# Triangular inverse with its mask in the eviction and two blocks of lookahead, and a compression MLP with stationary inputs, in a decoder step

## The edit

It edits several stages of the middle part, and one constant of the dense ones.

- `halves` cuts 544 columns into 272 and 272 everywhere.
- Gates: the weights are the stationary operand (128 columns are loaded, of which 32 count), 272 columns of activations stream, three passes for all tokens; the 32 x 544 result is copied out and transposed to token-major in five pieces.
- Inverse: the unmasked matrix is the stationary operand of the first product, and VectorE applies the level's mask while it copies the product out of PSUM, in place of ScalarE's copy. At level 0 the first product is taken with the identity, X and XT are set from masks (`paired`), and there is no second product. First products run two blocks ahead, with four buffers. The sample's two levels are masked in the same way.
- Compression: per row offset the rows are stationary (twice 128 sample windows, once 67 prompt windows with `pe`, step of 16 tokens) and the 256 columns of `w1` stream. VectorE copies the result, TensorE transposes it back. The values' `w2` product is made for 128 sample windows at a time. The bias turn, and the key part after the first layer, stand between pieces of the first layer.
- Transfers: the sample states are loaded after the last prompt block, and go to another place, conv tails are stored early, the key rows and half of `w1` are loaded while the sample's delta rule runs, the rest after the states are stored; the bias table goes to SyncE's queue.
- Attention over compressed rows: all four groups at once, scores of hidden windows set to a large negative number beforehand. In the sample attention, the compressed probabilities are spread by a mask so that two matmuls take the place of sixteen.

```diff
-            return x[:, 0:256], x[:, 256:NT]
+            return x[:, 0:HN], x[:, HN:NT]
...
+            e.wait_ge(tails_out, 32)
+            e.dma_start(S_smp, A["state_gdn"]).then_inc(st_in, 16)
+            e.dma_start(O["gdn_sp"], W["S"]).then_inc(sp_out, 16)
...
+            e.wait_ge(kv_out, 16)
+            cached_rows(0)
+            first_layer(0)
+            e.dma_start(flip, A["flip"]).then_inc(flip_in, 16)
...
+            e.wait_ge(sp_out, 16)
+            first_layer(1)
+            e.dma_start(w2, A["w2c"]).then_inc(w2_in, 16)
+            e.wait_ge(gdn_stored, 16)
+            src = bass.AP(table_dram.tensor, 0, [[1, P], [TAB, QH], [1, 512]])
+            e.wait_ge(t_out, 16)
+            e.dma_start(bfull, src).then_inc(bf_in, 16)
+            cached_rows(1)
+            for p in (2, 3):
+                e.wait_ge(units, U_CMP + 2 * p - 2)
+                first_layer(p)
...
+            for k in range(KC):
+                wh, wl = (w[0][:, 32 * k:32 * k + P] for w in (whi, wlo))
+                for q, (w, x) in enumerate(((wh, xhi), (wh, xlo), (wl, xhi))):
+                    start, stop = k + q == 0, k == KC - 1 and q == 2
+                    lo, hi = halves(x[:, k])
+                    mm(bank(4, HN), w, lo, start, stop)
+                    last = mm(bank(5, NT - HN), w, hi, start, stop)
+            last.then_inc(gates_mm, 1)
+            e.wait_ge(gates_row, 1)
...
             def first_product(m):
                 s, t = LEVELS[m]
-                e.wait_ge(l_ct, m + 1)
                 if m == 0:
                     e.wait_ge(r_low, 4)
                 if m >= 4:
                     e.wait_ge(l_x, m - 3)
-                if m >= 2:
-                    e.wait_ge(l_t1c, m - 1)
                 for h in range(GH):
-                    last = mm(out(m % 2, h, P), heads(CT[m % 2])[:, h], heads(of("X", t))[:, h])
+                    x = ident if s == 0 else heads(of("X", t))[:, h]
+                    last = mm(out(m % 4, h, P), heads(of("nl", t))[:, h], x)
                 last.then_inc(l_t1p, 1)
             def second_product(m):
                 s, t = LEVELS[m]
                 e.wait_ge(l_t1c, m + 1)
-                if m >= 3:
-                    e.wait_ge(l_x, m - 2)
-                b = 2 + 2 * (m % 3)
-                first, xt = heads(T1[m % 2]), heads(of("XT", t))
+                if m >= 6:
+                    e.wait_ge(l_x, m - 1)
+                b = 4 + 2 * (m % 2)
+                first, xt = heads(T1[m % 4]), heads(of("XT", t))
                 if s < LV - 1:
                     for h in range(GH):
                         mm(out(b, h, P), xt[:, h], first[:, h])
                     last = mm(out(b + 1, h, P), first[:, h], xt[:, h])
                 last.then_inc(l_t2, 1)
-            first_product(0)
-            for m in range(len(LEVELS)):
-                if m + 1 < len(LEVELS):
-                    first_product(m + 1)
+            for m in range(6):
+                first_product(m)
+            for m in range(4, len(LEVELS)):
+                if m + 2 < len(LEVELS):
+                    first_product(m + 2)
                 second_product(m)
...
+                for jj in range(lo, hi):
+                    j = 16 * jh + jj
+                    w = w1p[jh][:, jj]
+                    for c in range(2):
+                        x = segs[k][:, 2048 * c + j:2048 * c + j + CS * (P - 1) + 1:CS]
+                        mm(bank(3 * k + c, 256).rearrange("p (c n) -> p c n", c=2), x, w, j == 0, j == CB - 1)
+                    x = rows_p[k][:, j:j + CS * (WP - 1) + 1:CS]
+                    last = mm(bank(3 * k + 2, 256, WP).rearrange("p (c n) -> p c n", c=2), x, w, j == 0, j == CB - 1)
+                if hi == 16:
+                    last.then_inc(units, 2)
...
+            first_layer(0, 0)
+            first_layer(0, 1)
...
+            e.wait_ge(bf_in, 16)
+            e.wait_ge(flip_in, 16)
+            for h in range(4):
+                last = mm(bank(3 + h), flip[:, 0:P], bfull[:, h])
+            last.then_inc(turned_pe, 1)
+            e.wait_ge(cn_c, 1)
+            for h in range(4, QH):
+                last = mm(bank((7, 0, 1, 2)[h - 4]), flip[:, 0:P], bfull[:, h])
+            last.then_inc(turned_pe, 1)
+            e.wait_ge(turned, 1)
+            e.wait_ge(rows_in[1], 16 * 17)
+            first_layer(1, 0)
+            e.wait_ge(turned, 2)
+            e.wait_ge(bs_in, 16 * REP)
+            e.wait_ge(fp_in, 1)
+            for r in range(4):
+                for g in range(G):
+                    last = mm(ps[32 * r:32 * r + 32, 1024:1024 + KEYS], fpad[:, 16 - 16 * g:48 - 16 * g], biasS[:, g], g == 0, g == G - 1)
+            last.then_inc(turned_pe, 1)
+            hidden_turned(0)
+            first_layer(1, 1, 0, 8)
...
-            for m in range(len(LEVELS)):
-                e.wait_ge(l_t1p, m + 1)
-                if m >= 2:
-                    e.wait_ge(l_t2, m - 1)
-                e.activation(W[T1[m % 2]], bank(m % 2), ACT.Copy).then_inc(l_t1c, 1)
...
-                e.tensor_copy(heads(of("X", t), n, n), idb)
-                return e.tensor_copy(heads(of("XT", t), n, n), idb)
+                last = e.tensor_tensor(qk, qk, mtri, ALU.mult)
+                if t == 4:
+                    e.tensor_copy(heads("X", n, n), idb)
+                    last = e.tensor_copy(heads("XT", n, n), idb)
+                return last
...
             def masked(m):
                 s, t = LEVELS[m]
-                if m >= 2:
-                    e.wait_ge(l_t1p, m - 1)
-                e.tensor_tensor(heads(CT[m % 2]), heads(of("nl", t)), level_mask(s, P), ALU.mult).then_inc(l_ct, 1)
-            e.wait_ge(r_low, 4)
-            masked(0)
-            for m in range(len(LEVELS)):
+                e.wait_ge(l_t1p, m + 1)
+                e.tensor_tensor(heads(T1[m % 4] if s else of("X", t)), b3(m % 4, P), level_mask(s, P), ALU.mult).then_inc(l_t1c, 1)
+            def paired(m):
+                t = LEVELS[m][1]
+                pairs = cst[:, C_PAIR:C_PAIR + P].unsqueeze(1).broadcast_to([P, GH, P])
+                link(e.tensor_tensor(heads(of("XT", t)), heads(of("nl", t)), pairs, ALU.mult))
+                e.wait_ge(l_t1c, m + 1)
+                both = XX[t].rearrange("p (h i) -> p h i", i=P)
+                e.tensor_tensor(both, both, ident.unsqueeze(1).broadcast_to([P, 2 * GH, P]), ALU.add).then_inc(l_x, 1)
+            def added(m):
                 s, t = LEVELS[m]
-                if m + 1 < len(LEVELS):
-                    masked(m + 1)
-                e.wait_ge(l_t2, m + 1)
-                if m >= 4:
-                    e.wait_ge(l_x, m - 3)
-                b = 512 * (2 + 2 * (m % 3))
+                e.wait_ge(l_t2, m - 3)
+                b = 512 * (4 + 2 * (m % 2))
                 x, y = (XX[t], ps[:, b:b + 1024]) if s < LV - 1 else (W[of("XT", t)], ps[:, b + 512:b + 1024])
                 e.tensor_tensor(x, x, y, ALU.add).then_inc(l_x, 1)
...
+            every = sC.rearrange("p i h c -> p (i h) c")
+            link(e.tensor_reduce(cmx, every, AX, ALU.max))
+            e.tensor_tensor(every, every, cmx.unsqueeze(2).broadcast_to([P, 4 * QH, NCP]), ALU.subtract).then_inc(ac_dve, 1)
```

More of the change, by code:

```diff
@@ L63 @@
 HALF_K = KC // 2
+HN = NT // 2
 H_OUT = 2 * PROJ
@@ L537, in sum_squares @@
                 lo, hi = halves(sq)
-                mm(bank(banks, 256), ones, lo, first, last)
-                return mm(bank(banks + 1, NT - 256), ones, hi, first, last)
+                mm(bank(banks, HN), ones, lo, first, last)
+                return mm(bank(banks + 1, NT - HN), ones, hi, first, last)
             def group_norm(g):
@@ L583, in _ @@
             e.wait_ge(gw_lo, 1)
[L584 to L593 removed]
+            for k in range(KC):
[7 more added lines that the diff above has]
+            e.wait_ge(gates_row, 1)
+            for t in range(5):
+                n = P if t < 4 else NS
+                last = tr(bank(6, 32, n, 32 * t), gates_t[:, P * t:P * t + n])
+            last.then_inc(gates_tok, 1)
             for t in range(NKQ, len(HEADS)):
@@ L732, in _ @@
             for s in range(LVS):
-                e.wait_ge(g_dve, GDS.after(f"ct_{s}"))
+                e.wait_ge(g_dve, GDS.after(f"x_{s - 1}" if s else "xinit"))
                 for h in range(GH):
-                    last = mm(out(0, h, n, n), heads("CT", n, n)[:, h], heads("X", n, n)[:, h])
+                    last = mm(out(0, h, n, n), heads("nl", n, n)[:, h], heads("X", n, n)[:, h])
                 last.then_inc(g_pe, 1)
-                e.wait_ge(g_act, GCS.after(f"t1_{s}"))
+                e.wait_ge(g_dve, GDS.after(f"t1_{s}"))
                 for h in range(GH):
@@ L807, in _, with first_layer @@
-            last.then_inc(c_pe, 1)
-            e.wait_ge(c_act, 5)
+            def first_layer(k, jh, lo=0, hi=16):
+                p = 2 * k + jh
+                if lo == 0:
+                    for hc in range(2):
```

(59 more changed lines are left out.)

344 lines of the change are left out of this document (152 added, 192 removed).

## What the kernel has to compute

```python
h   = rmsnorm(x); z = h @ w_in                        # 48 column blocks of 128, and 32 columns of gates
y_a = short gated conv(z)                             # 512 wide
kc  = rmsnorm(compress(k rows)); vc = compress(v rows)
      # compress: windows of 32 rows, step 16: gelu((rows + pe) @ w1) @ w2, w1 4096 x 256, w2 256 x 128
y_b = g0 * attend(q, kc, vc) + g1 * attend(q, selected blocks) + g2 * attend(q, window)
      # at these lengths every block is selected
y_c = gated delta rule over chunks: per chunk solve (I + low) u = v*beta, (I + low) w = k*beta*exp(gc),
      low strictly lower triangular; then o and the new state
mix = concat(rmsnorm(y_a), rmsnorm(y_b), y_c); x2 = x + mix @ w_out
up  = causal conv3(rmsnorm(x2) @ ffn_up); y = x2 + (silu(gate half) * up half) @ ffn_down
```

## Where the time went without the edit

| | |
|---|---|
| median of 3 runs | 3329.32 us (3322.89 to 3329.73) |
| profiled execution | 3319.89 us |
| its span | 3317.8 us |
| TensorE busy | 3077.5 us, 93% |
| VectorE, ScalarE, GpSimd busy | 1123.9, 846.1, 130.5 us |
| mean granted TensorE clock | 0.937 |

### Profiler output for the unedited kernel

The page is one execution under the profiler, slowest core; times in us unless marked ns, Lnnn a source line. Parts: engine busy times, 40 slices in busy tenths (PEclk is TensorE's granted clock), DMA queues, the critical chain, the costliest instruction groups (busy, mean ns, idle before and its releaser), DMA issues.

```text
span 3317.8 us, 54491 instructions
## 1 busy us (share of the span) xinstructions
PE 3077.5 (93%) x22306; PEld 2923.3 (88%) x22306; DVE 1123.9 (34%) x1646; ACT 846.1 (26%) x1485; POOL 130.5 (4%) x297
## 2 busy tenths in 40 slices
PE   6999999966687978869979999999999999999999
PEld 5999999956674546659969999999999999999999
DVE  3322134232321016422243443344423444334432
ACT  3222246331120024331132222222212222122221
POOL 0000000000000000000000110011000110001100
PEclk9999999877867979869989999999999999999999
DMA  5222222110004010113312222322232222222223
GB/s 182 89 97 87 89 83 83 36 80 0 1 28 162 27 51 1 51 41 104 110 64 83 89 79 83 98 89 89 74 89 97 89 89 76 89 96 89 89 75 128
DMA packets 91784, 261.34 MB, mean 79 GB/s; under 512 B 10018, under 2 KB 27202, under 8 KB 89458
## 3 DMA queue, kind: packets, MB, share of 16 engines
q1 hardware_dynamic: 87522, 243.91, 22.4%
q10 hardware_dynamic: 4032, 15.11, 1.3%
q0 software_dynamic: 144, 1.11, 0.1%
HBM read 247.79 MB, written 16.50 MB: 80 GB/s over the span
## 4 chain that ended last, share of the span: by engine, by line
PE 71%; DVE 4%; ACT 2%; issue 1%; DMA 0%; SPq 0%; DVEq 0%; ACTq 0%; PEldq 0%
PE ps L511 70%; PE ps L515 1%; DVE arena L1578 1%; DVE x_whole L1415 1%; DVE x_lo L1419 0%; DVE arena L1708 0%; DVE arena L1706 0%; ACT arena L1280 0%; DMA out_tail_g<-arena 0%; DVE arena L1591 0%; DMA arena<-in_w1c 0%; DVE arena L1654 0%; DMA arena<-in_ffn_w 0%; ACT arena L1259 0%; ACT x_hi L1039 0%
## 5 line engine op out<-in xcount | busy, mean ns | idle before, releaser
L511 PE MATMUL ps<-x_hi,w_hi 128*128 128x256 f32 (+1 forms) x4864 | 1015.3, 290 | 40.9 <-DVE w_lo L1424 23.2
L511 PE MATMUL ps<-x_hi,w_lo 128*128 128x256 f32 (+1 forms) x4864 | 1011.2, 289 | 0.0
L511 PE MATMUL ps<-x_lo,w_hi 128*128 128x256 f32 (+1 forms) x4864 | 1008.6, 289 | 0.0
L1424 DVE TENSOR_TENSOR w_lo<-w_whole,w_hi 128x1024 fp32r<-128x1024 f32 (+2 forms) x432 | 486.5, 1127 | 1462.8 <-ACT w_hi L1048 1454.7
L511 PEld LDWEIGHTS ps<-x_hi,w_hi 128*128 128x128 f32 x4864 | 789.9, 190 | 48.3 <-DVE w_lo L1424 24.1
L1048 ACT ACTIVATE w_hi<-w_whole 128x1024 fp32r<-128x1024 f32 (+2 forms) x432 | 422.8, 979 | 1582.1 <-PE ps L511 1580.4
L511 PEld LDWEIGHTS ps<-x_lo,w_hi 128*128 128x128 f32 x4864 | 788.5, 190 | 0.0
L511 PEld LDWEIGHTS ps<-x_hi,w_lo 128*128 128x128 f32 x4864 | 783.4, 189 | 0.0
L511 PE MATMUL ps<-arena 128*128 128x128 f32 (+19 forms) x2960 | 625.6, 386 | 156.2 <-DVE arena L1578 54.4
L511 PEld LDWEIGHTS ps<-arena 128*128 128x128 f32 (+8 forms) x2960 | 478.6, 234 | 287.9 <-issue 110.1
L511 PE MATMUL ps<-act_lo,w_hi 128*128 128x256 f32 (+1 forms) x1408 | 290.8, 287 | 0.0
(11 more groups left out here) (193 smaller groups left out, 1202.5 us busy)
## 6 DMA issues: line engine op xcount, KB each, us to landing
w_whole<-in_w_up SPq DMA_DIRECT2D x176, 512.0 KB, 3.4
w_whole<-in_w_proj SPq DMA_DIRECT2D x96, 512.0 KB, 3.6
w_whole<-in_w_dn SPq DMA_DIRECT2D x64, 384.0 KB, 3.1
w_whole<-in_w_dn SPq DMA_DIRECT2D x64, 320.0 KB, 2.9
w_whole<-in_w_o SPq DMA_DIRECT2D x32, 512.0 KB, 3.5
arena<-in_w1c SPq DMA_DIRECT2D x8, 1024.0 KB, 5.1
arena<-in_cache_kt SPq DMA_DIRECT2D x48, 128.0 KB, 2.6
arena<-in_x_t SPq DMA_DIRECT2D x4, 1088.0 KB, 12.0
```

Of the source, the lines that this page charges most:

```text
L511: return e.matmul(out, lhsT, rhs, start=start, stop=stop, skip_group_check=True)
L1424: e.tensor_tensor(wlo[h % 2][:, 0:n], raw[h % SLOTS][:, 0:n], whi_f[h % 2][:, 0:n], ALU.subtract).then_inc(w_lo, 1)
```

## Expected

The prediction took TensorE to bound the kernel (71% of the span); its terms summed to 213.4 us, subtracted from the median of 3329.3 to forecast 3116 us, with a range of 3080 to 3185.

## Timing with the edit

Run time went down by 7.2%.

The changed kernel takes 3088.41 us (median of 4 runs, 3087.0 to 3090.25) against 3329.32 before: a ratio of 0.9281, 95% interval 0.9265 to 0.9297. That is 240.9 us less by the medians and 232.9 by the two profiled executions (3319.89 and 3087.0). The forecast was 3116, a gain of 213.4.

A forecast was written before the change was run, and what follows sets the result against it.

The forecast's parts named there:

- Gates: Gate sums: 96 matmuls with stationary weights take 12.0 us, plus 0.7, against 39.8 before: -27 us.
- levels: Levels of the triangular inverse: TensorE streams at full clock, two blocks ahead, 72.6 us against 161.4: -88.8 us.
- compressed attention: Attention over compressed rows: all scores at once, 26.8 us against 34.0, -7.2 us; bounds 21 and 31.
- the wait, the first layer and the tail: Compression: wait ahead of it -12.8 us, first layer -52.3 (to 87.3), from there to attention over compressed rows -17.1.
- The price for a strided load: Compression's first layer: 1.71 ns a column, 0.219 us per instruction, just under the 0.222 it hides behind.
- Rival (a): Compression's first layer: strided loads bound it, 53.7 us more, a total of 3170 us; chance 0.12.
- Halves of 272: All 544-column products: fixed part plus part per column gives the same sum, 0 us, with 24 kept either side.
- Rival (d): All 544-column products: a 272-column matmul is charged as the wider of today's two, +282 us, 3398 total; chance 0.04.
- Decay stage: Decay stage: two copies of the identity per block vanish, 8 x 0.34, -2.7 us.
- The sample's delta rule: Sample part of the delta rule: states land just as wanted, 0 us; -3 if early, +6 if slowed.
- Sample attention: Sample attention: 32 instructions, 7.0 us, become four with two bigger transposes and two masks: -5.5 us.
- Rival (b): Levels: two blocks ahead leave TensorE waiting, or its clock low; 55.9 us more, 3172 us total; chance 0.11.

The follow-up runs named there:

- half_stream: Kernel after, streaming only 128 of 256 weight columns per first-layer instruction of the compression, the values' stationary operand taken from contiguous columns: 3052.43 us.
- identity_back: Kernel after, with the two copies of the identity per block put back in the decay stage: 3089.94 us (2 runs).
- before_272: Kernel before, with the halves of 272 and 272 columns as its only edit: 3308.84 us, ratio 0.9955.

## Looking back

### Why the prediction was right or wrong, point by point

- **Gates, levels, the wait, the first layer, the tail and compressed attention** came within 2.6 us (the wait, the first layer and the tail in one sum). The keys' first layer took 44.44 us; with the values' 192 x 0.218 = 41.9 that makes 86.3 against 87.3 forecast. The price for a strided load was taken from the strided stream, for want of another; half_stream measured it at 0.218 us, so that choice was right. Rival (a), a load at twice that, did not come, but there was as little to spare as it said: load and stream tie. The terms of the compressed attention add up to 26.6 and not to 26.8, which changes nothing.
- **Levels: the time was right, the reason half.** The step was said to stream because first products run two blocks ahead. The runs show that one ahead does it, and that the kernel before would have with its mask one place earlier in VectorE's queue. The idle times of the earlier trace rows hinted at it: a mask that never idles is one that was queued. And the full clock was taken from a sentence that the earlier trace rows contradict: TensorE is busy for 39.68 of 39.78 us at the gates, at 0.57. Being busy alone did not tell that the levels would run at 1.00.
- **Halves of 272: the failed step.** "A fixed part and a part per column, the sum is the same: 0" took two widths, 256 and 288, for a line. Over five widths it bends, and 9,408 pairs made 14.0 us of that, inside the 24 kept for it. Rival (d) had the right place and the wrong sign.
- **Decay stage: the term of the copies**, 2.7, was about right: 2.9 of waiting. The other 4.1 of the 7.0 are TensorE's clock in the two profiles compared, which no experiment ties to the copies.
- **The median.** A gain worked out on one execution was subtracted from a median 9.4 us away from it; the executions of before scatter from 3319.2 to 3332.0 over all sets, those of after from 3087.0 to 3090.3, and the gap did not carry over. That is 8 of the 27.6 us by which the forecast was high.
- **The sample's delta rule** was to be even, -3 to +6: -0.4, with a wait of 2.8 us for the states inside it.
- **Sample attention**: 6.9 for 5.5; the stage moves by over 4 us between profiles with the same instructions in it, so nothing can be read from the 1.4 between them.
- Rival (b) did not come: the clock was 1.00 from 728 us to the end of the levels.

### What to carry to other kernels

When an engine that should stream waits for another, look at what stands ahead of the awaited instruction in that engine's queue: an instruction group that ends that engine's waits, with no idle time ahead of it and a long idle time ahead of its neighbour in the queue, may stand in the wrong place, and moving one line may be worth a rewrite. Of the three ways tried to cut 544 columns, equal parts were the cheapest. Before a change in a stage's time is given to an edit, look at the same stage in runs whose edits lie elsewhere: one with the same instructions took 27.2 to 31.2 us here, as the clock of TensorE differed.

### What the runs showed of the hardware that was not expected

A busy TensorE is not always at its full clock. In the sample's delta rule of the kernel after, with matmuls of 128 stationary and 4 streamed columns (first line), it was busy for all of these 5 us at half the clock, and the whole stage of 73.36 us stayed at 0.50:

```profile
839.68 5.49 PE L535 MATMUL ps<-arena 128*128 128x4 f32 x24
840.00:845.00 5.00, 5.00 (x24) 4.92 (x24) 0.00 (x0) 0.00 (x0) 0.00 (x0) 0.50 1.11 268
```

The attention over prompt rows, which no edit touched, took 149.2 to 158.9 us in the thirteen profiles, at mean clocks from 0.90 to 0.83. The kernel after stands at 152.81, before at 150.90. The shortest and the longest, from the end of the compressed rows' transposes to the start of the sample attention, are those of identity_back and before_272:

```profile
1029.52:1178.72 149.20, 124.45 (x673) 96.36 (x673) 82.64 (x206) 63.29 (x202) 0.00 (x0) 0.90 0.01 1
```

```profile
1234.94:1393.80 158.86, 134.24 (x673) 104.46 (x673) 82.81 (x205) 63.93 (x202) 0.00 (x0) 0.83 0.01 2
```

The same work is in the same order; its time moves with the clock that it happens to meet, and why the clock differs was not settled. That moves totals by up to some 10 us, which is why the stages, and not the totals, decided above.
